# Value projection of the memory tokens as one block ahead of the conv stage

### What does this kernel compute?

```python
def mem_kv(mem, g_mem, w_k, w_v):            # mem: 256 tokens x 2048
    mn = rmsnorm(mem, g_mem)
    k = (mn @ w_k).reshape(n, N_MEM, X_HEADS, X_HEAD_DIM)
    v = (mn @ w_v).reshape(n, N_MEM, X_HEADS, X_HEAD_DIM)   # w_v: 2048 x 2048
    return k, v

def layer(x, conv_prev, k_mem, v_mem, ...):
    xn = rmsnorm(x, norm_mix_g)
    u, v, bg, cg, xin, ga, gb = jnp.split(xn @ w_in, IN_SPLITS, axis=-1)
    v = layernorm(v, ln_v_g, ln_v_b)
    y_a = chunk_spatial_gate(u, v, w_spatial, b_spatial)     # u * (tril(W_s) v + b)
    conv, conv_state = causal_dwconv(cg * xin, conv_prev, conv_w)
    y_b = bg * conv
    merged = jax.nn.sigmoid(ga) * (y_a @ w_branch_a) + jax.nn.sigmoid(gb) * (y_b @ w_branch_b)
    h = x + merged @ w_mix_out
    h = h + cross_attn(rmsnorm(h, norm_x_g), k_mem, v_mem, w_q, w_x_out)
    h = h + jnp.square(jax.nn.relu(rmsnorm(h, norm_mlp_g) @ w_up)) @ w_down
    return h, v, conv_state
```

### What does the change do?

The eight V slabs leave the conv stage and stand in a row between the last `v` product and `cx0`, in TensorE's list, in the list of slabs and in ScalarE's list. Between them ScalarE does the layernorm tiles, two or three to each of the first four slabs; VectorE finishes all nine tiles ahead of `cx0`. V(s) now waits for ScalarE's copies of V(s-1), and Z(c) for VectorE's reads of Z(c-1). `Vo` writes eight separate places in `KX` (a tile that is otherwise a buffer for cached keys and values later), so that it waits for no store; the first load into `KX` waits for the eight stores.

```diff
-V_AFTER = {"cx1": 0, "bu0": 1, "bu1": 2, "bu2": 3, "bu3": 4, "bu4": 5, "bu5": 6, "bu6": 7}
@@ pe_order
+    o += [("V", s, mt) for s in range(8) for mt in range(2)]
     for n in CXBU:
         c = int(n[2])
         o += [("C", c), ("I", c)] if n[:2] == "cx" else [("B", c), ("Z", c), ("U", c)]
-        if n in V_AFTER:
-            o += [("V", V_AFTER[n], 0), ("V", V_AFTER[n], 1)]
@@ act_order
-    o += [("mbc",), ("lnsq",)] + [("vn", ti) for ti in range(9)]
+    o += [("mbc",), ("lnsq",)]
+    for s in range(8):
+        o += [("vn", ti) for ti in ((0, 1, 2), (3, 4), (5, 6), (7, 8))[s]] if s < 4 else []
+        o += [("Vb", s, 0), ("Vo", s), ("Vb", s, 1)]
     for c in range(8):
         o += [(n, c) for n in ("cs", "t0", "t0s", "pl", "pss")]
-        if c:
-            o += [("Vb", c - 1, 0), ("Vo", c - 1), ("Vb", c - 1, 1)]
-    o += [("Vb", 7, 0), ("Vo", 7), ("Vb", 7, 1)]
@@ dve_order
             if c == 0:
-                o += tiles(0, 1) + a + tiles(2, 3) + b + tiles(4)
-            elif c == 1:
-                o += a + tiles(5, 6) + b + tiles(7, 8)
-            else:
-                o += a + b
+                o += tiles(*range(9))
+            o += a + b
@@ slab_order
+    o += [(("V", s), "w_v", s, ("V", s, 1)) for s in range(8)]
     for n in CXBU:
...
-        if n in V_AFTER:
-            s = V_AFTER[n]
-            o.append((("V", s), "w_v", s, ("V", s, 1)))
@@ sync: stores
+            for s in range(8):
+                e.wait_ge(act_op, ACT["Vo", s])
+                e.dma_start(out=mv_o[:, s * 256:(s + 1) * 256], in_=KX[:, s * 256:(s + 1) * 256]).then_inc(kst_out, 16)
             e.wait_ge(dve_op, DVE["lf", 8])
             e.dma_start(out=chunkv_o[:, :], in_=vraw[:, 8, :]).then_inc(chunkv_out, 16)
-            for s in range(8):
-                e.wait_ge(act_op, ACT["Vo", s])
-                e.dma_start(out=mv_o[:, s * 256:(s + 1) * 256], in_=kst).then_inc(kst_out, 16)
@@ gpsimd: loads of cached keys and values
+                    if i == 0:
+                        e.wait_ge(kst_out, 16 * 8)
                     e.dma_start(out=kvr[i % NKV], in_=src[h, b, :, :]).then_inc(kv_in[i % NKV], 16)
@@ tensor, Z
-                    e.wait_ge(act_op, ACT["Vb", c, 1])
+                    if c:
+                        e.wait_ge(dve_op, DVE["z2", c - 1])
+                    else:
+                        e.wait_ge(act_op, ACT["Vb", 7, 1])
@@ tensor, V
                     if s:
-                        e.wait_ge(dve_op, DVE["z01" if mt == 0 else "z2", s - 1])
+                        e.wait_ge(act_op, ACT["Vo", s - 1] if mt == 0 else ACT["Vb", s - 1, 1])
@@ scalar, Vo
-                    if s:
-                        e.wait_ge(kst_out, 16 * s)
-                    e.activation(out=kst, in_=mb[0][:, 0:256], func=AF.Copy,
+                    e.activation(out=KX[:, s * 256:(s + 1) * 256], in_=mb[0][:, 0:256], func=AF.Copy,
```

### What did one profiled run look like?

How to read it: one execution, slowest core, us unless ns; L and a number is a source line. 1 busy time by engine, 2 the same in 40 slices (tenths; PEclk the granted TensorE clock), 3 DMA queues, 4 the chain that set the end, 5 groups by cost and what they waited for, 6 DMA issues and landing times.

```text
span 2268.3 us, 37202 instructions; the slowest of 8 cores (2252.9 to 2268.3 us)
## 1 busy us (share of the span) xinstructions
PE 2171.4 (96%) x15758; PEld 1419.4 (63%) x15758; DVE 952.1 (42%) x1065; ACT 329.6 (15%) x488; POOL 148.8 (7%) x284
## 2 busy tenths in 40 slices
PE   4999999999999998999999899999999999999994
PEld 2656666666666665656665566776677667766783
DVE  1272433232222221125336423862277237723676
ACT  2530110100111012211112411001100110011110
POOL 0000000000000010022221000000000000000000
PEclk8999999999999999999999999999999999999997
DMA  8645455545444497389999243443444434434444
GB/s 207 143 86 96 80 101 92 99 78 96 77 84 89 77 211 155 60 139 167 171 155 159 34 75 59 81 82 59 75 75 75 75 60 75 80 66 75 75 75 167
DMA packets 51281, 226.18 MB, mean 100 GB/s; under 512 B 6192, under 2 KB 8624, under 8 KB 32304
## 3 DMA queue, kind: packets, MB, share of 16 engines
q0 software_dynamic: 40320, 189.06, 48.1%
q1 hardware_dynamic: 10800, 34.75, 4.7%
HBM read 400.63 MB, written 12.20 MB: 182 GB/s over the span
## 4 chain that ended last, share of the span: by engine, by line
PE 91%; DMA 5%; DVE 2%; issue 1%; ACT 1%; DVEq 0%; POOL 0%; SPq 0%; ACTq 0%; POOLq 0%
PE PS L610 61%; PE PS L957 19%; DMA Z<-xT 2%; PE PS L642 2%; DMA wbuf<-w_mix 2%; PE PS L725 1%; PE PS L713 1%; PE PS L763 1%; PE PS L874 1%; DVE BIG L1554 1%; DMA UW<-cv 1%; PE PS L786 1%; PE PS L848 0%; PE PS L800 0%; PE PS L838 0%
## 5 line engine op out<-in xcount | busy, mean ns | idle before, releaser
L610 PE MATMUL PS<-BIG,wbuf 128*128 128x384 bf16 (+1 forms) x3840 | 635.2, 327 | 1.2 <-ACT UW L1085 1.2
L610 PE MATMUL PS<-Z,wbuf 128*128 128x384 bf16 x3648 | 600.0, 327 | 0.0
L610 PEld LDWEIGHTS PS<-BIG,wbuf 128*128 128x128 bf16 x3840 | 375.7, 98 | 253.6 <-issue 3.0
L610 PEld LDWEIGHTS PS<-Z,wbuf 128*128 128x128 bf16 x3648 | 356.1, 98 | 234.7 <-issue 3.2
L957 PE MATMUL PS<-M,wbuf 128*128 128x288 bf16 x2048 | 261.5, 286 | 0.1
L610 PE MATMUL PS<-M,wbuf 128*128 128x384 bf16 x1344 | 230.0, 327 | 11.6 <-DMA wbuf<-w_mix 7.5
L957 PEld LDWEIGHTS PS<-M,wbuf 128*128 128x128 bf16 x2048 | 200.3, 98 | 51.1 <-issue 0.4
L1468 DVE SCALAR_TENSOR_TENSOR UW<-PS,rbc 128x1152 f32<-128x1152 f32 x64 | 86.9, 1357 | 325.9 <-PE PS L610 315.9
L957 PE MATMUL PS<-UW,wbuf 128*128 128x288 bf16 x1536 | 199.7, 286 | 0.0
L610 PEld LDWEIGHTS PS<-M,wbuf 128*128 128x128 bf16 x1344 | 127.8, 98 | 93.7 <-issue 15.0
L1134 ACT ACTIVATE M<-UW 128x1152 bf16<-128x1152 f32 x64 | 74.4, 1163 | 748.8 <-DVE UW L1468 748.8
(11 more groups left out here) (192 smaller groups left out, 1304.7 us busy)
## 6 DMA issues: line engine op xcount, KB each, us to landing
wbuf<-w_up POOLq DMA_DIRECT2D x32, 1024.0 KB, 8.1
wbuf<-w_down POOLq DMA_DIRECT2D x32, 1024.0 KB, 8.1
Z<-xT SPq DMA_DIRECT2D x16, 577.0 KB, 9.4
BIG<-xT SPq DMA_DIRECT2D x16, 576.0 KB, 39.4
y<-BIG SPq DMA_DIRECT2D x16, 576.0 KB, 5.9
wbuf<-w_cx POOLq DMA_DIRECT2D x8, 1024.0 KB, 9.1
wbuf<-w_v POOLq DMA_DIRECT2D x8, 1024.0 KB, 11.6
wbuf<-w_bu POOLq DMA_DIRECT2D x8, 1024.0 KB, 10.2
```

Of the source, the lines that this page charges most:

```text
L610: m = e.matmul(a[:, t, 0:w], lhsT=wb[:, k0 + k, col:col + P], rhs=src[:, k0 + k, t * NW:t * NW + w], start=(k == 0), stop=(k == nk - 1))
```

### What were the times without the change?

| what | value |
|---|---|
| time, median of the runs | 2271.61 us |
| lowest run | 2270.12 us |
| the profiled execution's own time | 2270.08 us |
| its span, core 1 (slowest) | 2268.3 us |
| spans of the eight cores | 2252.9 to 2268.3 us |
| granted TensorE clock, mean of each core | 0.984 to 0.988 |
| PE busy | 2171.4 us, 96% |
| DVE busy, ACT busy | 952.1 us, 42%; 329.6 us, 15% |
| DMA queue of the weight slabs, share of 16 engines | 48.1% |
| PE waits in the stretch 100 to 500 us | 6.7 us in all |

### What did the forecast say?

TensorE was taken to bound the kernel around the change, with transfers bounding the new V block: 18.5 to 23 us cost less 3.5 us gained, about +17 us, giving 2289 us, 8 in 10 between 2280 and 2299 us.

### Did it help?

The kernel now needs 0.93% more time.

| | before | after |
|---|---|---|
| median | 2271.47 us | 2291.46 us |
| range of the undisturbed runs | 2270.12 to 2271.61 us | 2290.28 to 2294.76 us |
| spans of the eight cores in the profiled execution | 2252.9 to 2268.3 us | 2274.8 to 2288.5 us |
| granted TensorE clock, mean of each core | 0.984 to 0.988 | 0.980 to 0.984 |

The ratio is 1.0093, with a 95% interval of 1.0080 to 1.0105: the kernel became 20 us slower, under one per cent. In the runs for the experiments, where the kernel before ran again beside the changed ones, some executions took about 20 us longer with two neighbouring cores at a granted clock of 0.97 instead of 0.98, and a few up to 400 us longer with a whole die lower still; where that stretches a median or an interval, the length of the stage in the trace is compared instead.

The account below looks back on a forecast made before the run.

Parts of the forecast that it names:

- The rate of the loads: In the row of V slabs: 1.05 MB at 156 GB/s takes 6.7 us, each slab's 128 KB store adding up to 0.8 us.
- the middle of 6.7 to 7.5 us: Between slab landings from V(2) to cx0: predicted interval for each of six more slabs, load alone to load plus store.
- The block's length and cost: From the V row to cx0: cx0 starts at 164.7 to 169.5 us instead of 146.2 us, costing 18.5 to 23 us.
- The gain behind the block: At Z(0): its 3.47 us wait for the last layernorm tile disappears, counted as 3.5 us gained.
- the middle of the forecast: Whole kernel: block cost of 18.5 to 23 us less 3.5 us gained, about +17 us, forecast 2289 us.
- The other side: In the V row: most of eight loads queued early land almost at TensorE's pace, leaving only the 3.5 us gain, 2268 us.

### Why was the prediction right?

The forecast was 2289 us, 17 us slower, from a block of eight value slabs that waits for its loads; measured were 2291.46 us, 20 us slower, and the cause is the one named.

**The main cause.** With eight value slabs in a row, each feeding TensorE for 3.5 us, three slab buffers can't hold enough work to hide a load, and TensorE runs at the rate of the DMA engines, one slab in 7.2 us. In the block, from the first V to the first conv product, 51.6 us pass (mean of eight cores) where the matmuls need 27.9 us. With six of the eight loads left out, and all else in place, the block took 32.6 us and the kernel 2269.3 us, no more than before the change (2271.2 us beside it). With four slabs in a row instead of eight it took 23.8 us and the kernel 2277.8 us.

**The rate of the loads.** The prediction took 6.7 us for a slab from the mean rate of a stretch much later in the kernel (156 GB/s, 1000 to 1140 us) and up to 0.8 us for the store that goes with it; measured were 7.2 us in the mean. That stretch was not saturated from its start: for its first 10 us next to nothing moved, and from 1010.5 us on it reads

```profile
DMA packets 8899, 21.74 MB, mean 168 GB/s; under 512 B 976, under 2 KB 976, under 8 KB 8016
```

This is the rate of the block, where both DMA queues together filled the 16 engines at 167 GB/s. At 167 GB/s a slab and its store, 1.18 MB, are 7.1 us: the store counts in full, and the load alone is 6.3 us. That the middle of 6.7 to 7.5 us came out so near is in part luck, since a rate taken too low stood in for a part of the store. On the slowest core every wait of TensorE behind the third slab ended with a landing. As an estimate from the Trainium skill, "HBM Reference", section "Specifications (TRN2)", which gives about 358 GB/s of HBM for each core, the 2.10 MB that a slab reads would take 5.9 us. The trace shows 7.2 us with the outputs' stores between the slabs, so the measured interval is the one to plan with.

**The block's length and cost.** The forecast let the third slab land 8.2 us after its issue and the others follow at 6.7 to 7.5 us, so that the first conv product comes 47.8 to 52.6 us after the first V; measured were 51.6 us. On the slowest core the third slab landed 9.6 us after its issue and the six behind it 7.2 us apart in the mean. A store of 512 KB, the sample tokens' `v` output, was not in the sum, but on the slowest core it was issued at 163.73 us, 2.6 us before the first conv product began, so it can explain little of the block. From that length the forecast took eight V of 3.65 us, 29.2 us, and got a cost of 18.5 to 23 us. Back to back a V takes 3.49 us, eight 27.9 us, and the measured cost is 23.7 us.

**The gain behind the block.** The prediction counted the 3.47 us that the first Z unit used to wait for the last layernorm tile, since all nine tiles now finish before the conv stage. That wait is gone, and 4.2 us came back. The matmuls behind the old wait had run slowly as well (48 of them in 9.45 us against 8.05 us), some 1.7 us with the Z unit's own, which also vanished. Against that the matmuls behind the new block ran slowly: on the slowest core the first 240 took 41.33 us, against 39.67 us in the kernel without the six loads, a loss of 1.7 us there and of 1.0 us in the mean of the cores.

**The sum.** Against the middle of the forecast, +17 us, the block was 1.4 us longer, its matmuls 1.3 us shorter and the gain 0.7 us larger, which makes up the 19.5 us by which the stage from the `v` product to the keys' projection grew.

**The other side.** The strongest way to no loss was said to be that most of the eight loads are queued early and land almost at TensorE's pace. Slab i takes the buffer of slab i-3, so only two of the eight were in place when the block began, and the third was asked for 0.9 us before; the rest were asked for one at a time as V units ended. With the loads' wait taken out the time did go to about that of the kernel before.

**What was not on the path.** ScalarE holds V(1) up for 3.3 us, a wait that the change made and the prediction did not mention. With the copies put ahead of the layernorm tiles V(1) ran without it, and the stage went from 340.8 to only 340.0 us: what is lost there is time that TensorE would otherwise have spent waiting for the next slabs. The eight places for the outputs, put alone into the kernel before, left it at 2271.3 us against 2271.2 us.

### What carries over to other kernels?

Before units are moved, compare what each weight slab feeds (here 3.5 us of matmuls for a V slab, 15.8 us for a conv slab) with what it takes to land on a full queue (7.2 us): thin units cost nothing when scattered among thick ones, since the mean of the mixture (here 11.7 us for sixteen conv and eight V slabs) exceeds the landing time, and in a row each one behind the prefetched ones costs about the difference. A stage with TensorE at 99% and the DMA engines at half load, as here before, says that the mean is fine, not that any order of the same slabs is. Take the landing time from a stretch of the trace where the queue is saturated from start to end, not from the median over the kernel nor from a stretch with an idle part, and add every store that falls into the row of slabs at the same rate.

### What did the runs show of the hardware that was not expected?

Behind the longer pauses the matmuls ran slower. TensorE after the change, core 3, stretch by stretch: us, PE busy (x matmuls), granted clock, DMA share, GB/s.

```profile
114.00:118.00 4.00, 3.65 (x32) 1.00 0.69 123
118.00:126.00 8.00, 5.02 (x31) 0.79 0.97 160
...
138.30:145.50 7.20, 5.82 (x32) 0.69 1.04 162
145.50:153.50 8.00, 3.65 (x32) 0.97 0.99 166
153.50:160.30 6.80, 5.05 (x32) 0.78 1.04 161
...
166.30:175.00 8.70, 8.69 (x43) 0.80 1.01 165
175.00:190.00 15.00, 15.00 (x93) 1.00 0.49 111
```

After the two pauses of 4.3 and 4.5 us the granted clock of the next stretch is a mix of its two levels (0.69 and 0.78 in the mean, where 1 is 2.4 GHz and 0.5 is 1.2 GHz), and the same 32 matmuls take 5.82 and 5.05 us; after pauses of 1.4 and 1.7 us they took 3.65 us. Behind the pause of 3.3 us at V(1) they were slow too (clock 0.79 in the second line); on the other cores the units behind pauses of 2.3 to 4.0 us were slow in some cases and not in others. The Trainium skill, "TensorE: Matmul & The Clock Gate", section "Part 1: The HAM clock gate", says that the clock follows how busy TensorE has been of late, and the trace agrees. In the block this cost next to nothing, since TensorE waited for a landing after the slow units as well (1.42 and 1.74 us); behind the block, where nothing waits, it cost some 1.7 us on the slowest core (41.33 against 39.67 us for 240 matmuls) and 1.0 us in the mean of the eight (289.2 against 288.2 us behind the block in the kernel without the six loads).
